# A routed mixture-of-experts kernel: routing and experts in one block, and the last pair's w2 in two column halves

## The diff under test

The two stages become one function with one block, so the barrier between them goes. VectorE makes the first pair's selection from one of the eight position tables, and the rest of the tables and the item lists come after the first gather's indices. The first pair is written out with experts known ahead (0 to 3), so engines wait for the lists (`items_done`) only where they need them. TensorE starts the first pair with two of four transposes, and puts the other two behind chunks 0 and 1. In the last pair w2 is loaded as two halves of the columns; the first half's sums, adds and stores come between chunks 10 and 11.

```diff
+            step(nc.vector.tensor_scalar(tab_pos[:, 0:NE, :], posm[:].rearrange("p t e -> p e t"), -1.0, None, ALU.add))
+            step(nc.vector.tensor_copy(cnt[:], ps[:, 1, 0:NE]))
+            for u in range(2):
+                ins = nc.vector.tensor_tensor(
+                    sel[:, :, HALF[u]], ...
+            ins.then_inc(sel_done, 1)
...
+            slots_of(nc, dve, r, ps[:, 3, :], 1)
+            for b in range(1, BLKS):
                 ins = nc.vector.tensor_scalar(tab_pos[:, b * NE:(b + 1) * NE, :], ...
...
+            nc.vector.tensor_copy(items[:, 0:2, :], itf[:]).then_inc(items_done, 1)
+            dve.wait_ge(items_done, 1)
...
+            def load(i, d, experts, uses, halves=False):
...
+                    if halves and d >= 8:
+                        h = d // 2 % 2
+                        sp.dma_start(raw[:, n, u].rearrange("p (k n) -> p k n", k=2), io.w2_v[:, bass.ds(experts[u], 1), :].rearrange(
+                            "p e (k n) -> p (e k) n", n=D)[:, d % 2 * 2:d % 2 * 2 + 2, h * HC:(h + 1) * HC]).then_inc(raw_in[n], 16)
+                        continue
...
+            for h in range(2):
+                cols = slice(h * HC, (h + 1) * HC)
+                for t in range(NT):
+                    sp.wait_ge(added, full * NT + (NT * (h + 1) + t + 1))
+                    sp.sem_inc(sp_go, 1)
+                    sp.dma_start(io.out[t * P:(t + 1) * P, cols], x2[:, t, cols]).then_inc(stored, 16)
...
+            def down_half(i, d):
+                w = chunk(i, d, False)
+                for kr in range(2):
+                    k = d % 2 * 2 + kr
+                    for c in range(2):
+                        for u in range(2):
+                            mm = nc.tensor.matmul(ps[HALF[u], YB + d // 2 % 2 * 2 + c, :], hT[:, k, HALF[u]],
+                                                  w[:, u, kr * HC + c * FE:kr * HC + (c + 1) * FE], start=k == 0, stop=k == KC - 1)
+                mm.then_inc(used[d % E_RING], 1)
+
+            def last_sums(k, h):
+                pe.wait_ge(lo_done, k * 4 + (2 + 2 * h))
+                for t in range(NT):
+                    if t >= 2 or h:
+                        pe.wait_ge(added, k * NT + (NT + h * NT + t - 1))
+                    for c in range(2):
+                        out, part = ps[:, SUMS[t % 2] + c, :], slice((2 * h + c) * 512, (2 * h + c + 1) * 512)
+                        nc.tensor.matmul(out, selT[:, t * P:(t + 1) * P], y_hi[:, part], start=True, stop=False)
+                        mm = nc.tensor.matmul(out, selT[:, t * P:(t + 1) * P], y_lo[:, part], start=False, stop=True)
+                    mm.then_inc(sum_mm, 1)
...
             def pair(i, first, final):
-                pe.wait_ge(xt_done, i * XR + XR)
-                up_or_gate(i, 0, G, first)
+                if first:
+                    pe.wait_ge(sel_done, 1)
+                    first_table()
+                    count_items()
+                    pe.wait_ge(rows_in, 16)
+                    transpose_x(0)
+                    transpose_x(1)
+                    for d in range(4):
+                        pe.wait_ge(xt_done, d + 1)
+                        up_or_gate(i, d, G, first)
+                        if d < 2:
+                            transpose_x(d + 2)
+                else:
+                    pe.wait_ge(xt_done, i * XR + XR)
+                    up_or_gate(i, 0, G, first)
                 if not final:
                     table(i + 1)
-                for d in range(1, 8):
+                for d in range(4 if first else 1, 8):
...
+                if final:
+                    for d in (8, 9, 10):
+                        down_half(i, d)
+                    pe.wait_ge(selt_done, i + 1)
+                    last_sums(i, 0)
+                    down_half(i, 11)
+                    last_sums(i, 1)
+                    return
...
+                for c in range(4):
+                    act.wait_ge(used[HALF_END if final and c < 2 else DOWN_END], i * 2 + 2)
+                    nc.scalar.activation(y_hi[:, c * 512:(c + 1) * 512], ps[:, YB + c, :], ACT.Copy, ...
...
+                for c in range(4):
...
+                    if final and c % 2:
+                        for t in range(NT):
+                            last_add(i + 1, c // 2, t)
```

More of the change, by code:

```diff
@@ L1631, in route_stage @@
         M = [sb(f"M{n}", [P, NT, NE]) for n in range(3)]
-        gm = [sb(f"gm{n}", [P, NT, NE]) for n in range(2)]
-        posm = sb("posm", [P, NT, NE])
+        gm = [nc.alloc_sbuf_tensor_at(f"gm{n}", [P, NT, NE], F32, offset=picks_at + 4 * NT * NE * n) for n in range(2)]
+        posm = nc.alloc_sbuf_tensor_at("posm", [P, NT, NE], F32, offset=picks_at + 4 * NT * NE * 2)
         desc = sb("desc", [P, PER])
@@ L1648, in route_stage, with full_pairs, item @@
         itf = sb("itf", [1, 2, N_ITEMS])
-        init, xg_zeroed = sem("r_init"), sem("r_xg_zeroed")
+        xcode, xexp, flag, rank, onesr = (nc.alloc_sbuf_tensor_at(n, [NJ, NX], F32, offset=lists_at + 4 * NX * m) for m, n in enumerate(
+            ("xcode", "xexp", "flag", "rank", "onesr")))
+        fc = (xcode, xexp)
+        r_init, xg_zeroed, items_done = sem("r_init"), sem("r_xg_zeroed"), sem("r_items_done")
         msd, recd, rstdd, tpd, turnd, turnd2 = (sem(n) for n in (
             "r_ms", "r_rec", "r_rstd", "r_tp", "r_turn", "r_turn2"))
-        go, lgm, act_exp, chain = (sem(n) for n in ("r_go", "r_lgm", "r_exp", "r_chain"))
-        m_done, pos_mm, xt_done, xt_mm = sem("m_done"), sem("pos_mm"), sem("r_xt_done"), sem("r_xt_mm")
+        lgm, act_exp, chain = (sem(n) for n in ("r_lgm", "r_exp", "r_chain"))
+        m_done, pos_mm, it_done, it_mm = sem("m_done"), sem("pos_mm"), sem("r_it_done"), sem("r_it_mm")
+        val_done = sem("r_val_done")
+        used = [sem(f"ew_used{n}") for n in range(E_RING)]
+        go, sp_go, init = sem("e_go"), sem("e_sp_go"), sem("e_init")
+        sel_done, tab_mm, slot_done, rows_in = r.sel_done, r.tab_mm, r.slot_done, r.rows_in
+        mid_done, xt_mm, xt_done = sem("e_mid_done"), sem("e_xt_mm"), sem("e_xt_done")
+        silu_done, hid_done, ht_mm, ht_done = (sem(n) for n in ("e_silu", "e_hid_done", "e_ht_mm", "e_ht_done"))
+        hi_done, lo_done, selt_done = sem("e_y_hi_done"), sem("e_y_lo_done"), sem("e_selt_done")
+        sum_mm, added, stored = sem("e_sum_mm"), sem("e_added"), sem("e_stored")
         block = ctx.enter_context(nc.Block())
         ps = s.ps
+        G, U, YB, XB = 0, 1, 2, 6
+        HB, TB = 2, 7
+        XR = KT // 4
+        SUMS = (XB, G)
+        HALF_END = 9 % E_RING
+        HC = D // 2
+        HALF = (slice(0, SLOTS), slice(SLOTS, P))
+        UP_END, DOWN_END, GATE_END = 7 % E_RING, 11 % E_RING, 3
+        def full_pairs(eng):
+            return eng.value_load(items[0:1, 2, 0:1], min_val=NE // 2 - 1, max_val=N_ITEMS // 2 - 1)
+        def item(eng, row, k, top):
+            return eng.value_load(items[0:1, row, bass.ds(k, 1)], min_val=0, max_val=top)
         @block.sync
@@ new lines, in pair @@
+            def pair(i, first, final):
+                if first:
+                    experts, ahead = (0, 1), (2, 3)
+                else:
+                    experts = [item(sp, 1, i * 2 + u, NE - 1) for u in range(2)]
+                    ahead = experts if final else [item(sp, 1, i * 2 + (2 + u), NE - 1) for u in range(2)]
+                if first:
+                    for d in range(E_PRE):
+                        load(i + 1, d, ahead, 1)
+                for d in range(E_RING + (E_PRE if first else 0), E_STEPS):
+                    load(i, d, experts, i * 2 + 1, final)
+                if not final:
+                    for d in range(E_PRE if first else 0, E_RING):
+                        load(i + 1, d, ahead, i * 2 + 2)
@@ new lines, in _ @@
+            pair(0, True, False)
+            sp.wait_ge(items_done, 1)
+            full = full_pairs(sp)
+            with sp.Fori(1, full) as i:
+                pair(i, False, False)
+            pair(full, False, True)
+            for h in range(2):
+                cols = slice(h * HC, (h + 1) * HC)
+                for t in range(NT):
+                    sp.wait_ge(added, full * NT + (NT * (h + 1) + t + 1))
+                    sp.sem_inc(sp_go, 1)
+                    sp.dma_start(io.out[t * P:(t + 1) * P, cols], x2[:, t, cols]).then_inc(stored, 16)
@@ L1669, in _ @@
+            sp.wait_ge(stored, 2 * NT * 16)
         @block.gpsimd
@@ L1684, in _, with gather @@
             pool.wait_ge(r.x2_stored, 16 * NT)
[L1685 to L1689, removed]
+            def gather(k):
+                pool.wait_ge(slot_done, k + 1)
+                pool.sem_inc(go, 1)
+                pool.indirect_dma_start(out=xg[:], out_offset=None, in_=io.x2,
+                                        in_offset=bass.IndirectOffsetOnAxis(ap=r.next_i[:, 0:1], axis=0),
+                                        bounds_check=T - 1, oob_is_err=False).then_inc(rows_in, 16)
+            gather(0)
```

(127 more changed lines are left out.)

248 lines of the change are left out of this document (47 added, 201 removed).

## What the kernel has to compute

```python
def reference(x, ...):                         # x (1, 512, 2048) float32, one layer
    h = rms_norm(x, norm1_w)
    x = x + hybrid_mixer(h, w_in, ...)         # attention and delta-rule heads, output projection
    h = rms_norm(x, norm2_w)
    return x + hierarchical_moe(h, ...)

def hierarchical_moe(h, w_group, b_group, w_expert, b_expert, w1, w3, w2):
    group_logits = xt @ w_group + b_group                     # 4 groups, the best one is taken
    expert_logits = (xt @ w_expert + b_expert).reshape(n_tok, 4, 8)
    top_p, top_local = lax.top_k(jax.nn.softmax(in_group, axis=-1), 2)   # two experts of its eight
    gate = group_gate * top_p / jnp.sum(top_p, axis=-1, keepdims=True)
    ...
    hid = jax.nn.silu(xb @ w1[e]) * (xb @ w3[e])               # 2048 -> 512
    y = hid @ w2[e]                                            # 512 -> 2048
    # every token: the sum of its two experts' outputs times their gates
```

## The kernel as it stood

| what | value |
|---|---|
| median of three runs | 2326.33 us |
| profiled execution | 2324.35 us, span 2322.7 us |
| TensorE matmul, busy | 2107.5 us (91%) |
| VectorE, busy | 746.8 us (32%) |
| DMA, share of 16 engines, and GB/s, 1305 to 1315 us | 1.02, 423 |
| the same, 1335 to 1337 us | 0.00, 0 |
| the same, 2000 to 2200 us | 1.01, 418 |
| TensorE's granted clock, 1325 to 1339 us; 1341 us on | 0.50; 1.00 |
| last item list written (VectorE) | 1324.07 to 1324.27 us |
| one table of the steady pairs to the next (line 2058) | 2130.18 to 2191.60 us, 61.42 us |
| last add (VectorE, line 2006) ends | 2314.71 us |

### One profiled run, no edit

How to read it: one execution, slowest core, us unless ns; L and a number is a source line. 1 busy time by engine, 2 the same in 40 slices (tenths; PEclk the granted TensorE clock), 3 DMA queues, 4 the chain that set the end, 5 groups by cost and what they waited for, 6 DMA issues and landing times. The chain is left out here.

```text
span 2322.7 us, 25801 instructions
## 1 busy us (share of the span) xinstructions
PE 2107.5 (91%) x9822; PEld 1353.2 (58%) x9822; DVE 746.8 (32%) x1151; ACT 538.1 (23%) x938; POOL 167.0 (7%) x167
## 2 busy tenths in 40 slices
PE   5999998999799999976999499999999999999997
PEld 5888886677588787865877334444443344433343
DVE  4121121453546455552222312222222222222222
ACT  4221221444333333423222111111110111111110
POOL 0000000000122222240000100000000000000000
PEclk8999999999899999987999699999999999999999
DMA  5334331242331213054430789999999999999996
GB/s 214 115 109 141 112 126 63 91 122 87 109 118 46 99 45 108 0 163 138 158 109 19 314 347 401 417 413 417 417 412 421 420 417 422 422 420 417 417 416 262
DMA packets 141020, 549.70 MB, mean 237 GB/s; under 512 B 19395, under 2 KB 44070, under 8 KB 89126
## 3 DMA queue, kind: packets, MB, share of 16 engines
q1 hardware_dynamic: 128918, 512.26, 56.6%
q0 software_dynamic: 12048, 36.71, 4.5%
HBM read 526.90 MB, written 30.41 MB: 240 GB/s over the span
## 5 line engine op out<-in xcount | busy, mean ns | idle before, releaser
L2080 PE MATMUL ps<-e_raw,e_xT 128*64 128x512 f32 x2016 | 453.9, 600 | 1.2 <-ACT e_xT L1957 1.2
L2080 PEld LDWEIGHTS ps<-e_raw,e_xT 128*64 128x64 f32 x2016 | 140.8, 139 | 283.6 <-issue 282.0
L2089 PE MATMUL ps<-e_raw,e_hT 128*64 128x512 f32 x1024 | 223.3, 594 | 0.9 <-DVE e_hT L2034 0.9
L1999 DVE TENSOR_TENSOR x<-ps,x 128x2048 f32<-128x2048 f32 x60 | 137.5, 2292 | 225.5 <-PE ps L2109 225.5
L430 PE MATMUL ps<-hT_hi,w_hi 128*128 128x512 f32 x512 | 199.9, 390 | 6.6 <-DVE w_lo L407 6.6
L432 PE MATMUL ps<-hT_hi,w_lo 128*128 128x512 f32 x512 | 199.7, 390 | 0.0
L431 PE MATMUL ps<-hT_lo,w_hi 128*128 128x512 f32 x512 | 199.6, 390 | 0.0
L177 PE MATMUL ps<-hT_hi,f_hi 128*128 128x512 f32 x384 | 159.2, 415 | 5.3 <-PEq L88 2.7
L407 DVE TENSOR_TENSOR w_lo<-w_raw,w_hi 128x2048 fp32r<-128x2048 f32 x32 | 73.3, 2292 | 264.2 <-ACT w_hi L366 264.2
L2089 PEld LDWEIGHTS ps<-e_raw,e_hT 128*64 128x64 f32 x1024 | 72.3, 137 | 139.7 <-issue 137.9
L178 PE MATMUL ps<-hT_lo,f_hi 128*128 128x512 f32 x384 | 153.6, 400 | 0.0
(11 more groups left out here) (328 smaller groups left out, 2804.8 us busy)
## 6 DMA issues: line engine op xcount, KB each, us to landing
e_raw<-in_w SPq DMA_DIRECT2D x380, 1024.0 KB, 11.6
w_raw<-in_w_in SPq DMA_DIRECT2D x32, 1024.0 KB, 5.2
f_raw<-in_w_in SPq DMA_DIRECT2D x48, 512.0 KB, 3.7
o_raw<-in_w_o SPq DMA_DIRECT2D x16, 1024.0 KB, 5.1
proj_scratch<-p_stage POOLq DMA_DIRECT2D x8, 1024.0 KB, 8.8
s_qkv<-proj_scratch SPq DMA_DIRECT2D x8, 768.0 KB, 5.1
proj_scratch<-f_stage SPq DMA_DIRECT2D x12, 512.0 KB, 4.2
d_raw<-proj_scratch SPq DMA_DIRECT2D x8, 768.0 KB, 5.9
```

The costliest lines, as they stand in the source:

```text
L1999: nc.vector.tensor_tensor(x2[:, t, :], ps[:, YB:YB + 4, :].rearrange("p c n -> p (c n)"), x2[:, t, :], ALU.add).then_inc(added, 1)
L2080: mm = nc.tensor.matmul(ps[HALF[u], bank, :], xT[:, k, HALF[u]], w[:, u, j * FE:(j + 1) * FE], start=k == 0, stop=k == KT - 1)
L2089: mm = nc.tensor.matmul(ps[HALF[u], YB + c, :], hT[:, k, HALF[u]], w[:, u, c * FE:(c + 1) * FE], start=k == 0, stop=k == KC - 1)
```

## A guess before measuring

TensorE and the DMA engines were both taken as near full in the steady pairs. The start's 4.6 us plus the tail's 5.0 us, 9.6 us off 2326.33, gave 2316.7 us, range 2311 to 2322.

## Measured

The edit hardly moved the run time (-0.35%).

The changed kernel took 2315.37 us (median of seven runs, 2313.13 to 2320.61) and the kernel before, on the same chips, 2324.76 us (seven runs). The ratio is 0.9965, 95% interval 0.9956 to 0.9974: about 8 us less (0.0035 x 2324.76 = 8.1), faster by 0.26 to 0.44%.

What follows compares the result with a forecast made beforehand.

Steps and rivals of the forecast that it cites:

- the two sources: Gain at the start, 4.6 us, from an earlier weight stream and TensorE, and in the last pair, 5.0 us, from halves.
- The hand-over: Between routing and first pair: gather issued about 1.1 us earlier in one block, first transpose at 1328.2, 3.0 us earlier.
- The order of the transposes: First pair: two of four transpose groups moved behind chunks 0 and 1 remove waits on ScalarE worth 1 to 1.9 us.
- The steady pairs keep their work, so the shift should reach the end.: Middle pairs, 61.4 us each: work unchanged, TensorE and DMA engines near full, so the start's 4.6 us reaches the end.
- Which of the two full resources carries the gain: From the first pair on: weight stream and TensorE both start 4 to 6 us earlier, taken as 4.6; both near full.
- The tail: Last pair: columns 0 to 1023 summed, added and stored behind chunk 10, half the work left behind chunk 11; 5.0 us gained.
- The delay of chunk 11: Last pair: the first half's work ahead of chunk 11 delays it by about 4.7 us, to end near 2303.5.
- the stores: End of kernel: last store carries half the bytes with little queued ahead of it, saving nearly 2 us more.
- the term of the adds: Last pair: with half the copies, sums and adds behind chunk 11, adds end near 2311.4 instead of 2314.7.
- The danger named: First pair: second gather, its table behind chunk 3, arrives late; with chunk 11's delay no gain, 2325 us; same time given 0.24.

## Review

### Why the prediction was right, and where it missed

The forecast was 2316.7 us, 9.6 us less than before; the measured time is 2315.37 us, and the ratio of 0.9965 makes it 8.1 us less (6.0 to 10.2). Direction, size and the two sources were right. The main cause is shown by doing each part alone. With the one block and the new order of the first pair, but the last pair as before, the kernel took 0.9983 of the time before (0.9974 to 0.9991), and its trace had 3.7 us less up to the last pair's hid. With only the last pair in halves it took 0.9991 (0.9982 to 1.0, the edge of the noise), and its trace had 5.0 us less after the last pair's hid. In the traces of the whole change it is 3.4 us in the first stretch (988.69 against 992.11, from the routing block's first operation) and 4.2 us in the second (36.20 against 40.40). Point by point:

- **The hand-over.** The forecast had the first transpose 3.0 us earlier; it is 2.3 us. The earlier issue of the gather gives 0.9 us (forecast 1.1). But from issue to transpose the gather takes about 9.1 us in all six kernels with one block (8.96 to 9.25 us), so the boundary, with 10.55 us from issue to transpose, had cost only 1.4 us beyond it. The step that missed is the gather's landing: the first transpose was put at 38.0 us after the block's first operation and came at 38.65. In the kernel before, the gather's last packet moved between 1329.5 and 1329.75 us, so an issue 1.1 us earlier puts it past 1328.2 already; and in the kernel after, the transpose started 0.5 to 0.8 us behind the last packet (1332.0 to 1332.25, then 1332.76). On a gather's cost the Trainium skill ("DMA: Bandwidth & Descriptors", section "Anatomy of one DMA — SWDGE (gpsimd) path") gives about 2.0 us plus the bytes at 436 GB/s. By that, an estimate for the 0.35 MB that the gather's queue moved is 2.8 us. The measured 9.1 us, with all DMA engines busy with weights meanwhile, decides here; no run had the gather without those loads, so their share in it is not shown.
- **The order of the transposes.** Forecast 1 to 1.9 us for the waits on ScalarE; with all transposes put back ahead of chunk 0 the first pair's hid came 1.85 us later, the later rise of the clock included. The first pair's hid came 4.76 us earlier than before (forecast 4.6). That this met the forecast although the first transpose came 0.6 us later than forecast is in part luck: the clock rose 5.1 us after the first transpose and no longer 9.6, which the forecast did not count.
- **"The steady pairs keep their work, so the shift should reach the end."** This step failed. The pairs keep their work but not their length: 1.34 of the 4.76 us are gone at the last pair. In each middle pair TensorE waits about 4 us for VectorE's selection, and a stretch of 6.8 us at half clock begins near its return, in the kernel before and after alike. Before, the clock falls 0.65, 0.78, 0.87, 0.89 and 0.91 us ahead of the return in the first five middle pairs; after, it falls 0.35 us behind the return in the first, and 0.11, 0.52, 0.70 and 0.83 us ahead of it in the next four. So 1.94 us more of half clock fall on work, which costs 0.97 us. A longer first wait for the selection (4.32 against 3.96 us, in every merged kernel) costs 0.36 us. Together that is 1.33 us of the 1.34. From then on the pairs take 61.4 us in both. How much is lost is luck of where the first pair ends. With the first pair's hid 1.85 us later, by its transposes all ahead of chunk 0, the return lay 1.45 us behind the fall, and the last hid came as early as in the changed kernel (988.76 us); with the weight stream restarted 5.0 us later one stretch was 3.4 us long and the last hid came at 986.26 us. With spare matmuls in the wait of every middle pair the clock stayed at 1.00 and the first pairs took 59.1 us. The Trainium skill ("TensorE: Matmul & The Clock Gate", section "HAM oscillation — how this bites in real kernels") describes tiles that each start at the low clock because the engine idles between them; the granted clock of 0.50 around every such return agrees.
- **Which of the two full resources carries the gain.** The forecast let both start earlier and left it open. It is TensorE: with the weight stream restarted 5.0 us later the time was the same, 0.9969 of before. The stream has a lead there but no spare rate: with TensorE's idle time filled, five stretches from hid to hid took 59.1 us, then TensorE waited 21.2 us for weights in all and they took 61.6 us on average. The kernel gained 3 to 4 us and not the 28 us that pairs of 59.1 us would give ((61.0 - 59.1) x 15).
- **The tail.** Forecast 5.0 us, measured 4.2 us in the trace. The delay of chunk 11 was right (it ends 21.3 us after the last hid and not 16.4, 4.9 us later; forecast 4.7), and the stores gave 2.4 us (forecast nearly 2). Too large was the term of the adds: they end 1.8 us earlier and not 3.3. The forecast halved all that follows chunk 11, but the time from its end to the first sum fell from 3.54 to 2.31 us only, 0.54 us more than half, and from the first sum to the last add's end from 12.51 to 7.01 us, 0.75 us more than half; with 0.24 us of chunk 11's extra delay that is the missing 1.5 us. In the second half's sums the clock is at 0.50 from about 2307.3 to 2310.7 us, as it is for 3.4 us in the last sums of the kernel before, so this cost stays whole where the work is halved. With ten spare matmuls ahead of these sums the clock stayed at 1.00 and the last add ended 0.9 us sooner. The end of the stores itself differs by 1.5 us between two executions with the old tail, so the size of the stores' 2.4 us is not shown as closely.
- **The danger named.** The fear was that the second gather, now behind chunk 3, comes too late. It was issued at 1354.74 us and its rows were used at 1366.80, with no wait in the trace.

### What to carry to other kernels

A boundary between two blocks costs only what it takes beyond the longest thing in flight across it: measure from the issue of that transfer to its first use with and without the boundary (here 10.55 and 9.1 us) before counting the whole gap as gain. A start moved earlier is passed on only through what follows. Where the bottleneck engine idles some microseconds in every round, look at where its low clock begins against its return, round by round: here rounds of 60.7 to 62.3 us all came to 61.4 us within five rounds, and a difference of 1.85 us ahead of them was gone. Before idle time is filled, ask what the next resource can give: here its lead lasted five rounds. At the end of a kernel, split the last reduction so that half of its adds and stores run behind the last weights, but don't halve what has a fixed part, such as the wait ahead of the sums and the stretch at the low clock.

### What the runs showed of the hardware

- In each of the 14 middle pairs of the kernels before and after, TensorE idled about 4 us and its clock was at 0.50 for 6.8 us from near its return. The same wait of 4.3 us with equal matmuls behind it was in one other kernel followed by 3.4 us at 0.50. From the first transpose after the routing to the full clock it took 9.6 and 9.8 us in the two kernels with a boundary, and 3.4, 5.1, 5.1, 5.3, 5.5 and 8.5 us in the six merged ones. What decides between these was not found.
- All 16 DMA engines show a share of 1.01 at 418 GB/s in stretches where TensorE never waits for weights, and where a stream restarted 5 us later costs nothing. A full share did not show by itself whether TensorE would wait; it did so only when pairs of 59.1 us had used up the lead, and then at 421 to 422 GB/s.
- The last pair's w2 in rows of 4 KB moved at 412 GB/s between 2262 and 2285 us, against 420 GB/s for whole rows in the kernel before. The 2% were not felt: TensorE did not wait for weights there.
